# Stick-breaking weights times v: one matmul per block of keys for both heads, instead of one per head

### What is the reference?

```python
def stick_breaking(q, k, v):
    outs = []
    for blk in range(S // SB_BLOCK):
        t0 = blk * SB_BLOCK
        t1 = t0 + SB_BLOCK
        z = jnp.einsum('bthd,bshd->bhts', q[:, t0:t1], k[:, :t1]) * scale
        ...
        a = jnp.where(valid, jnp.exp(jax.nn.log_sigmoid(z) + log_stick), 0.0)
        outs.append(jnp.einsum('bhts,bshd->bthd', a, v[:, :t1]))
    return jnp.concatenate(outs, axis=1)
```

### What does the change do?

In `times_v` a block of keys takes one matmul. The stationary operand is both heads' v (128x128), the moving one both heads' weights (256 columns: two halves of the queries, and in each 64 columns for each head). The output is 128 partitions by 256 columns, four blocks of head by head; the two in which v and weights are of the same head are read, the other two are not. The transposes are written so that the two heads of a block stand side by side, and the copy of the result to `sbt_f` becomes two copies, one for each half of the partitions.

```diff
@@ weights_transposed
                 for n in range(2 * (b1 - b0)):
-                    h, b = divmod(n, b1 - b0)
+                    b, h = divmod(n, 2)
                     for r in range(2):
@@ times_v
                 for b in range(b0, b1):
-                    for h in range(2):
-                        half = slice(h * SB_DH, (h + 1) * SB_DH)
-                        last = nc.tensor.matmul(px[half, 2, 0:P].rearrange("p (r q) -> p r q", r=2), vs[:, g, b, sub, half],
-                                                aT[:, :, 64 * (h * (b1 - b0) + b - b0):64 * (h * (b1 - b0) + b - b0) + 64],
-                                                start=(k in FIRST_UNIT and b == b0), stop=(k in LAST_UNIT and b == b1 - 1))
+                    at = P * (b - b0)
+                    last = nc.tensor.matmul(px[:, 2, 0:2 * P].rearrange("p (r n) -> p r n", r=2), vs[:, g, b, sub, :], aT[:, :, at:at + P],
+                                            start=(k in FIRST_UNIT and b == b0), stop=(k in LAST_UNIT and b == b1 - 1))
@@ block.scalar
-                    nc.scalar.activation(sbt_f[:, G, i * P:(i + 1) * P], px[:, 2, 0:P], ACT.Copy).then_inc(sbt_ready, 1)
+                    for h in range(2):
+                        half = slice(h * SB_DH, (h + 1) * SB_DH)
+                        moved = nc.scalar.activation(sbt_f[half, G, i * P:(i + 1) * P].rearrange("p (r q) -> p r q", r=2),
+                                                      px[half, 2, 0:2 * P].rearrange("p (r h q) -> p r h q", r=2, h=2)[:, :, h, :], ACT.Copy)
+                    moved.then_inc(sbt_ready, 1)
```

### Where does the old version spend its time?

One profiled execution on the slowest core, in us unless ns is written; L12 is line 12 of the kernel. 1 busy time (PEld: TensorE's weight loads), 2 busy tenths in 40 slices (PEclk: granted clock), 3 DMA queues, 4 the chain that ended last, 5 costly groups with the idle time before them and its releaser, 6 DMA issues.

```text
span 1689.7 us, 25207 instructions
## 1 busy us (share of the span) xinstructions
PE 1650.5 (98%) x9680; PEld 1370.3 (81%) x9680; DVE 1054.0 (62%) x1350; ACT 662.4 (39%) x1130; POOL 752.9 (45%) x311
## 2 busy tenths in 40 slices
PE   5999999999999999999999999999999999999998
PEld 5887877776989898988888998787888888888876
DVE  6788788767548484742212367699674838383736
ACT  5666666301224343420002166425343443535352
POOL 1012111245535353623334842663758584858550
PEclk9999999999999999999999999999999999999999
DMA  9012121285755261413111454637675665748272
GB/s 353 26 56 95 39 79 60 88 311 212 270 219 205 99 228 41 163 38 137 50 50 50 164 186 143 236 120 269 230 310 198 261 243 205 301 158 349 91 293 100
DMA packets 62133, 284.12 MB, mean 168 GB/s; under 512 B 7892, under 2 KB 8788, under 8 KB 51928
## 3 DMA queue, kind: packets, MB, share of 16 engines
q1 hardware_dynamic: 50000, 254.38, 40.0%
q10 hardware_dynamic: 12040, 28.47, 4.5%
HBM read 247.15 MB, written 35.67 MB: 167 GB/s over the span
## 4 chain that ended last, share of the span: by engine, by line
PE 76%; DVE 11%; DMA 4%; issue 3%; ACT 3%; POOL 1%; SPq 1%; ACTq 0%; POOLq 0%; DVEq 0%
PE ps L885 6%; PE ps L887 6%; PE ps L886 6%; PE ps L1294 6%; PE ps L1296 6%; PE ps L1295 6%; PE ps L971 5%; PE ps L1339 4%; PE ps L1338 4%; PE ps L1337 4%; PE ps L972 4%; PE ps L973 4%; DMA ada_r<-ada_rows 2%; PE ps L1175 2%; DVE acc L2133 2%
## 5 line engine op out<-in xcount | busy, mean ns | idle before, releaser
L1294 PE MATMUL ps<-w_hi,f_hi 128*128 128x512 f32 x440 | 174.8, 397 | 4.6 <-issue 2.7
L1296 PE MATMUL ps<-w_hi,f_lo 128*128 128x512 f32 x440 | 174.4, 396 | 0.0
L1295 PE MATMUL ps<-w_lo,f_hi 128*128 128x512 f32 x440 | 174.4, 396 | 0.0
L650 POOL TENSOR_TENSOR w_hi<-raw,zero 128x1024 fp32r<-128x1024 f32 x34 | 68.7, 2019 | 230.6 <-PE ps L887 112.9
L663 POOL TENSOR_TENSOR w_lo<-raw,w_hi 128x1024 fp32r<-128x1024 f32 x16 | 41.7, 2615 | 229.7 <-ACT w_hi L1417 202.5
L738 POOL TENSOR_TENSOR w_lo<-w,w_hi 128x1024 fp32r<-128x1024 f32 x34 | 85.0, 2505 | 110.1 <-ACT w_hi L1826 65.0
L1339 PE MATMUL ps<-ring,w_hi 128*128 128x512 f32 x336 | 134.0, 399 | 0.0
L1338 PE MATMUL ps<-ring,w_lo 128*128 128x512 f32 x336 | 132.4, 394 | 0.0
L1337 PE MATMUL ps<-ring,w_hi 128*128 128x512 f32 x336 | 131.7, 392 | 0.0
L2092 DVE TENSOR_TENSOR_SCAN uu<-uu 128x512 f32<-128x512 f32 (+7 forms) x96 | 99.9, 1082 | 37.7 <-ACT uu L1510 37.6
L2517 DVE TENSOR_TENSOR hid<-hid,ps 128x512 f32<-128x512 f32 x48 | 32.7, 683 | 131.2 <-PE ps L1339 131.2
(11 more groups left out here) (306 smaller groups left out, 4795.0 us busy)
## 6 DMA issues: line engine op xcount, KB each, us to landing
ring<-ops SPq DMA_DIRECT2D x42, 2048.0 KB, 8.3
raw<-wstream SPq DMA_DIRECT2D x104, 512.0 KB, 3.5
ada_r<-ada_rows SPq DMA_DIRECT2D x32, 512.0 KB, 4.9
w<-wstream SPq DMA_DIRECT2D x32, 512.0 KB, 3.3
extra<-aops SPq DMA_DIRECT2D x12, 1024.0 KB, 7.7
r_lo<-aops SPq DMA_DIRECT2D x10, 1024.0 KB, 6.1
r_hi<-aops SPq DMA_DIRECT2D x10, 1024.0 KB, 8.4
aops<-as_r ACTq DMA_DIRECT2D x16, 512.0 KB, 3.7
```

The lines of the kernel that those rows point to most:

```text
L1294: nc.tensor.matmul(bank, fh, wh, start=start, stop=False, skip_group_check=skip)
L1295: nc.tensor.matmul(bank, fh, wl, start=False, stop=False, skip_group_check=skip)
L1296: return nc.tensor.matmul(bank, fl, wh, start=False, stop=stop, skip_group_check=skip)
```

### What were the times without the change?

| what | value |
| --- | --- |
| time, median of 3 runs | 1691.95 us (1691.9 to 1692.79) |
| the profiled execution's own time | 1691.52 us |
| span of the profiled execution | 1689.7 us |
| TensorE matmuls busy | 1650.5 us (98%) |
| TensorE weight loads busy | 1370.3 us (81%) |
| VectorE busy | 1054.0 us (62%) |
| ScalarE busy | 662.4 us (39%) |
| GpSimd busy | 752.9 us (45%) |
| mean granted TensorE clock | 0.997 of full |
| `times_v` matmuls, first and last start | 77.7 and 327.4 us |

### What was predicted before the run?

The prediction took TensorE to bound the stick-breaking stage: 144 blocks at 0.434 instead of 0.218 us add 31.0 us, less about 1 us from waits, giving 1722 us, between 1716 and 1727; slower by over 0.2%: 95%.

### Faster or slower?

Run time went up by 1.3%.

The changed kernel took 1715.49 us (median of four runs, 1713.63 to 1716.33) against 1691.93 us (1690.72 to 1692.79) for the kernel before on the same chip: 23.6 us more, a ratio of 1.0134 with a 95% interval of 1.0119 to 1.0149. The profiled execution has a span of 1714.5 us at a mean granted clock of 0.996.

A forecast was written before the change was run, and what follows sets the result against it.

The forecast's parts named there:

- TensorE sets the pace of the stage: Stick-breaking stage: TensorE is busy 98% of the span, so its time cost or saving shows in the end almost in full.
- where the prediction had put about 1 us: The few waits of TensorE elsewhere may take back about 1 us of the added time.
- The old pairs run side by side: Times-v product before: the two heads' half-array matmuls overlap, records start 0.0545 us apart, a block costs 0.218 us.
- A full-array f32 record of 256 columns: Times-v product after: 0.217 us between starts, two records a block, so 0.434 us a block.
- The strongest way to the other side: Product's 256-column f32 records start 0.12 us apart, a block costs 0.24 us, about 1693 us; within 0.2%: 3%, faster: 2%.
- The transposes' order and the doubled copies: Transposes only change order; 32 copies to sbt_f become 64 smaller ones on ScalarE, busy 39%, not on the path.
- The sum: Times-v product over all 144 blocks: 144 x (0.434 - 0.218) = +31.0 us of TensorE time.

### Why was the prediction right in its direction and too high in its sum?

The main cause of the outcome, 1715.49 us against 1691.93, is that the two heads' matmuls no longer run side by side in the two halves of the array. When the kernel before was made to use one half for both heads, with the same number, shape and order of matmuls, records started 0.109 us apart instead of 0.0545, and it took 1720.58 us against 1690.41 in the same session, 30.2 us more. The changed kernel pays this in another form: one full-array matmul of 256 columns for each block, of which two output blocks in four are thrown away, 0.432 us a block instead of 0.218.

The Trainium skill, "TensorEngine Tiling (Array Packing)", Key Properties, says that tiles of the array operate independently and can load weights and multiply in parallel. The trace agrees: two records of different halves started 0.007 us apart, and sixteen took 1.09 us against 1.96 in one half.

Point by point:

- TensorE sets the pace of the stage, so its time shows almost in full: right. Its busy time in the stage grew by 23.5 us and the stage by 22.2; 1.3 us went into waits that shrank from 1.8 to 0.5 us, where the prediction had put about 1 us.
- The old pairs run side by side, 0.218 us a block: right. With both heads sent to one half, a block took twice that (4 x 0.109 us).
- A full-array f32 record of 256 columns takes 0.217 us, a block 0.434: right, 0.216 and 0.432 measured. The strongest way to the other side, 0.12 us for such a record, did not come true.
- The transposes' order and the doubled copies are off the path: right to within about a microsecond. With those two parts alone the kernel took 1692.25 us, against 1691.15 for the kernel before in the same session.
- The sum, 144 x (0.434 - 0.218) = +31.0 us (multiplied out, 31.1): this step failed. It took the rate inside a run of matmuls for its whole cost and left out what each of the 48 units pays at its ends, which is more in the old form. Two ends give time back. First, the step from the last projection matmul to the product was 0.32 to 0.33 us before and 0.23 after in units beside 512-column tiles, and 0.21 and 0.12 beside 256-column ones. There are 45 such units, and together they give back 4.2 us; in the other three the step is 0.57 us in both kernels. Second, from the first start to the next transposes a unit of four blocks took 1.025 us before, which is 16 x 0.0545 + 0.153, and after 1.820, which is 8 x 0.216 + 0.092. The 0.06 us between the two remainders is the same in the shorter units, so 48 x 0.06 = 2.9 us come back. Most of it, 0.05 us, is seen in the starts: the second pair of a half-array run starts 0.16 us after the first instead of 0.109.
- With these and the measured 0.432 us a block, 144 x (0.432 - 0.218) = 30.8, and 30.8 - 4.2 - 2.9 - 1.3 = 22.4 us, against a measured growth of the stage of 22.2. Outside the stage the profiled span grew by 2.6 us, which is within what the kernel's own runs differ by (1688.6 to 1693.9 us). The prediction did not count that either, and it made the miss smaller, which is luck: the time ended 0.5 us below the range.

That the ends are real was seen with a full-array product of half the columns, which leaves half of the product out. At 0.224 us a block of array time, against 0.218, it had 5.8 us less TensorE busy time in the stage than the kernel before, where the same working gives 144 x 0.006 - 4.2 - 2.9 = -6.2. TensorE's waits there grew by 2.4 us, the stage became 3.4 us shorter, and the kernel took 1687.86 us against 1691.15 for the kernel before in the same session.

The Trainium skill, "TensorEngine Tiling (Array Packing)", Key Properties, says that a change of tiling mode, not merely of the tile, drains TensorE. The longer step ahead of a half-array product (0.32 us against 0.23) agrees with it, since the projection before it uses the whole array. The runs show the longer step and that it is absent in the full-array forms, not what happens inside the engine.

### What carries over to other kernels?

Two matmuls with stationaries of 64 columns that write different halves of the partitions cost about as much as one of them: a pair of records 0.109 us here, and one full-array record of the same columns 0.112. So merging them into one full-width matmul saves no array time even with the same number of columns; here it also took both heads' columns, half of the output was waste, and the product took twice the array time. Judge this by the distance between starts, not by the length or the number of records. When such a rate is turned into a sum, add what each run of matmuls pays at its two ends: here about 0.15 us for each short run more in one form than in the other, 48 times.

### What did the runs show of the hardware that was not expected?

- Overlap between the halves of the array reaches past direct neighbours. With four records of one head ahead of four of the other, a unit of two blocks took 0.66 us in either order; with eight ahead of eight, the second head's series began 0.006 us after the fifth record of the first, while three records of the first had not started. That order took 1701.77 us, against 1691.15 for alternating heads and 1720.58 (in a session where alternating heads took 1690.41) with both heads in one half and no overlap at all. The Trainium skill, "TensorE: Matmul & The Clock Gate", Part 3, What overlaps and what doesn't, says that matmuls start and end strictly in program order. These starts do not fit that for matmuls on different halves, and here the measurement decides.
- A short run of half-array matmuls begins slowly: the second record on each half starts 0.16 us after the first, later ones 0.109 us apart, while full-array records of the same columns start 0.112 us apart from the first on (0.108 us for the first step).
